# Retention's backward part: another order of the steps on every engine

### Which function is being tuned?

```python
def step(state, inp):                                   # one chunk of 128 positions, all 8 heads
    qi, ki, vi = inp
    inner = jnp.einsum('bhcd,bhed->bhce', qi, ki) * decay_in
    inner = jnp.einsum('bhce,bhev->bhcv', inner, vi)
    cross = jnp.einsum('bhcd,bhdv->bhcv', qi * q_decay, state)
    new_state = state * chunk_decay + jnp.einsum('bhcd,bhcv->bhdv', ki * k_decay, vi)
    return new_state, inner + cross

ret = _rms(forward + backward)                          # over the 128 values of a head
o_b = silu(g_r) * ret
```

### What was edited?

Each step of the backward pass gets a number, its turn, in units of a tile. Each engine's list is its steps sorted by tile number plus turn. The PSUM groups are numbered in the sorted order too. What each step computes is the same.

```diff
-    groups2 = [("Q", 0), ("G", 0), ("TK", 0), ("T2", 0)]
-    for i_ in range(16):
-        groups2 += [("A", i_), ("Q", i_ + 1), ("P", i_), ("U", i_), ("G", i_ + 1), ("O", i_ - 1), ("TK", i_ + 1), ("T2", i_ + 1)]
-    groups2 = [(k_, i_) for k_, i_ in groups2 if 0 <= i_ < (15 if k_ == "U" else 16)] + [("O", 15)]
+    TURN2 = {'k2b': -2.5, 'qr2': -1.75, 'gs': -1.55, 'Q': -1.2, 'snap': -1.1, 'sg': -1.05, 'G': -1.0, 'TK': -0.9, 'U': -0.9, 'qkt': -0.9, 'qprod': -0.85, 'q2f': -0.45, 'T2': -0.35, 'q2t': -0.3, 'pow': -0.25, 'sadd': -0.25, 'y2': -0.2, 'A': -0.2, 'P': -0.15, 'sqo': -0.1, 'ad': -0.05, 'rr': 0.3, 'y1': 0.5, 'ob': 1.35, 'O': 1.4}
+
+    def steps2(*kinds):
+
+        return [(kind, i) for _, i, kind in sorted((i + TURN2[kind], i, kind) for kind in kinds for i in range(16)
+                                                   if not (i == 15 and kind in ("U", "sadd", "gs", "k2b")) and (i or kind != "snap"))]
+
+    groups2 = steps2("Q", "G", "TK", "T2", "A", "P", "U", "O")
...
     def pe_p2(pe):
         def free2(*e):
 
             n = place2[e] - 4
             if n >= 0:
-                pe.wait_ge(TAKEN2[groups2[n][0]], groups2[n][1])
+                kind, i = groups2[n]
+                if kind == "P":
+                    pe.wait_ge("sqo", i)
+                pe.wait_ge(TAKEN2[kind], i)
+            else:
+                pe.wait_ge(*[("kprod", 15), ("vcopy2", 31), ("sadd_f", 14), ("sadd_f", 13)][n + 4])
...
-            if t == 15:
-                queries(0)
             if t >= 1:
                 forward_update(t - 1)
...
+        for kind, i in groups2:
+            if kind == "O":
+                turned_outputs(pe, free2, i)
+            else:
+                steps[kind](i)
```

More of the change, by code:

```diff
@@ L1240, in build_nc @@
     LEAD = 5
-    groups2 = [("Q", 0), ("G", 0), ("TK", 0), ("T2", 0)]
-    for i_ in range(16):
-        groups2 += [("A", i_), ("Q", i_ + 1), ("P", i_), ("U", i_), ("G", i_ + 1), ("O", i_ - 1), ("TK", i_ + 1), ("T2", i_ + 1)]
-    groups2 = [(k_, i_) for k_, i_ in groups2 if 0 <= i_ < (15 if k_ == "U" else 16)] + [("O", 15)]
+    TURN2 = {'k2b': -2.5, 'qr2': -1.75, 'gs': -1.55, 'Q': -1.2, 'snap': -1.1, 'sg': -1.05, 'G': -1.0, 'TK': -0.9, 'U': -0.9, 'qkt': -0.9, 'qprod': -0.85, 'q2f': -0.45, 'T2': -0.35, 'q2t': -0.3, 'pow': -0.25, 'sadd': -0.25, 'y2': -0.2, 'A': -0.2, 'P': -0.15, 'sqo': -0.1, 'ad': -0.05, 'rr': 0.3, 'y1': 0.5, 'ob': 1.35, 'O': 1.4}
[3 more added lines that the diff above has]
+    groups2 = steps2("Q", "G", "TK", "T2", "A", "P", "U", "O")
+    assert groups2[-1] == ("O", 15)
     place2 = {e: n for n, e in enumerate(groups2)}
@@ L1326, in pool_p2, with roots @@
                 decayed("f", i - LEAD - 1)
[L1327 to L1342, removed]
+        def roots(i):
             pool.wait_ge("rr2", i)
@@ L1346, in pool_p2, with normed @@
             p.tensor_tensor(out=rr2[:, i, :], in0=rr2[:, i, :], in1=half_t[:], op=ALU.pow).then_inc(*C.inc("r2", i))
+        def normed(i):
             pool.wait_ge("r2", i)
@@ L1352, in pool_p2 @@
                             op=ALU.mult).then_inc(*C.inc("y2", i))
+        for kind, i in steps2("gs", "qr2", "k2b", "y2", "pow"):
+            if kind == "gs":
+                decayed("b", i)
+            elif kind == "qr2":
+                query_sum(i)
+            elif kind == "k2b":
+                keys_back(i)
+            elif kind == "pow":
+                roots(i)
+            else:
+                normed(i)
+                if i == 8:
+                    pool.wait_ge("TK_ps", 8)
+                    pool_weights4(pool, 0)
+        pool.wait_ge("TK_ps", 15)
+        pool_weights4(pool, 1)
+        pool.wait_ge("T2_ps", 15)
+        pool_weights4(pool, 2)
     def pe_p2(pe):
@@ L1358, in free2 @@
             if n >= 0:
-                pe.wait_ge(TAKEN2[groups2[n][0]], groups2[n][1])
+                kind, i = groups2[n]
[4 more added lines that the diff above has]
+                pe.wait_ge(*[("kprod", 15), ("vcopy2", 31), ("sadd_f", 14), ("sadd_f", 13)][n + 4])
         def queries(i):
             free2("Q", i)
-            if i == 0:
-                pe.wait_ge("kprod", 15)
             pe.wait_ge("w_q2", "in")
@@ L1369, in gates @@
             free2("G", i)
-            if i == 0:
-                pe.wait_ge("vcopy2", 31)
             pe.wait_ge("w_g2", "in")
@@ L1379, in turned_pairs @@
             free2("TK", i)
-            if i == 0:
-                pe.wait_ge("sadd_f", 14)
             pe.wait_ge("qr2", i)
@@ L1391, in turned_queries @@
             free2("T2", i)
-            if i == 0:
-                pe.wait_ge("sadd_f", 13)
             pe.wait_ge("q2", i)
@@ L1427, in pe_p2, with scores @@
                     mm_group(pe, bank(2 + half), [(h_own[:, k, tile2(t)], wv2[:, k, hs]) for k in range(8)]).then_inc(*C.inc("V2_ps", 2 * t + half))
-            if t == 15:
-                queries(0)
             if t >= 1:
                 forward_update(t - 1)
[L1432 to L1436, removed]
+        def scores(i):
             free2("A", i)
@@ L1444, in pe_p2, with outputs @@
             m.then_inc(*C.inc("A_ps", i))
-            if i < 15:
-                queries(i + 1)
+        def outputs(i):
+            t = 15 - i
             free2("P", i)
@@ L1456, in pe_p2, with backward_update @@
             m.then_inc(*C.inc("P_ps", i))
[L1457 to L1470, removed]
+        def backward_update(i):
+            free2("U", i)
+            pe.wait_ge("k2b", i)
+            for h in range(8):
+                m = pe.e.matmul(pair2("U", i)[64:128, h * 128:(h + 1) * 128], lhsT=k2d[i % 2][:, h, :], rhs=OBt[:, 15 - i, h, :],
+                                start=True, stop=True)
+            m.then_inc(*C.inc("U_ps", i))
+        steps = {"Q": queries, "G": gates, "TK": turned_pairs, "T2": turned_queries, "A": scores, "P": outputs, "U": backward_update}
+        for kind, i in groups2:
+            if kind == "O":
+                turned_outputs(pe, free2, i)
+            else:
+                steps[kind](i)
     def turned_outputs(pe, free2, i):
@@ L1495, in gate, with pairs_turned @@
             a.activation(out=SG2[i % 2][:], in_=heads2(pair2("G", i)), func=AF.Silu).then_inc(*C.inc("sg", i))
-        def turned(i):
+        def pairs_turned(i):
             act.wait_ge("TK_ps", i)
@@ L1501, in turned, with queries_turned @@
             a.copy(out=QKT[i % 2][:], in_=pair2("TK", i)[:]).then_inc(*C.inc("qkt", i))
+        def queries_turned(i):
             act.wait_ge("T2_ps", i)
@@ L1521, in act_p2, with squares @@
                 snap("f", t, t)
-        gate(0)
-        turned(0)
-        for i in range(16):
+        def squares(i):
             act.wait_ge("P_ps", i)
             a.activation(out=Sst[:, 15 - i, :, :], in_=heads2(pair2("P", i)), func=AF.Square, scale=float(128.0 ** -0.5)).then_inc(*C.inc("sqo", i))
[L1527 to L1534, removed]
+        steps = {"sg": gate, "qkt": pairs_turned, "q2t": queries_turned, "sqo": squares, "ob": output}
+        for kind, i in steps2("sg", "qkt", "q2t", "sqo", "ob", "snap"):
+            if kind == "snap":
+                snap("b", i, 15 - i)
+            else:
+                steps[kind](i)
     def dve_p2(dve):
@@ L1587, in dve_p2, with decayed_scores @@
                                 op=ALU.mult).then_inc(*C.inc("k2f", t))
-            if t == 15:
-                query_products(0)
             if t >= 1:
                 new_state("f", t - 1, ps4[2 + (t - 1) % 2])
-        decayed_queries(0)
-        for i in range(16):
+        def decayed_scores(i):
             dve.wait_ge("A_ps", i)
@@ L1601, in dve_p2, with gated @@
                             in1=Dt[:].rearrange("p (q a) c -> p a q c", a=2), op=ALU.mult).then_inc(*C.inc("ad", i))
-            if i < 15:
-                query_products(i + 1)
-                new_state("b", i, pair2("U", i))
+        def gated(i):
             dve.wait_ge("sqo", i)
@@ L1609, in dve_p2, with square_sums @@
             v.tensor_tensor(out=y12[:], in0=heads2(pair2("P", i)), in1=SG2[i % 2][:], op=ALU.mult).then_inc(*C.inc("y1", i))
-            if i < 15:
-                decayed_queries(i + 1)
+        def square_sums(i):
+            dve.wait_ge("sqo", i)
             v.tensor_reduce(out=rr2[:, i, :], in_=Sst[:, 15 - i, :, :], op=ALU.add, axis=AXX).then_inc(*C.inc("rr2", i))
+        steps = {"qprod": query_products, "q2f": decayed_queries, "ad": decayed_scores, "y1": gated, "rr": square_sums}
+        for kind, i in steps2("qprod", "q2f", "ad", "y1", "rr", "sadd"):
+            if kind == "sadd":
+                new_state("b", i, pair2("U", i))
+            else:
+                steps[kind](i)
     END2 = 15
```

### What does the profiler show before the change?

How to read it: one execution, slowest core, us unless ns; L and a number is a source line. 1 busy time by engine, 2 the same in 40 slices (tenths; PEclk the granted TensorE clock), 3 DMA queues, 4 the chain that set the end, 5 groups by cost and what they waited for, 6 DMA issues and landing times.

```text
span 2244.4 us, 48596 instructions; the slowest of 8 cores (2224.4 to 2244.4 us)
## 1 busy us (share of the span) xinstructions
PE 2066.5 (92%) x18202; PEld 1141.0 (51%) x18202; DVE 923.8 (41%) x1385; ACT 1338.8 (60%) x1862; POOL 689.8 (31%) x833
## 2 busy tenths in 40 slices
PE   4875799999999999999998988879998899999998
PEld 4663455565556555655654444444443344444444
DVE  7896641424153324423134456643333512313214
ACT  3776799999999999989994345542212311010110
POOL 3784266102552025340002557740000010110110
PEclk9996999999999999999999999989999999999999
DMA  9792553535463545474246100142205242451537
GB/s 144 103 134 35 133 97 35 104 33 98 54 105 49 86 63 78 71 86 86 21 123 133 20 1 1 17 80 34 49 1 103 66 38 29 47 51 17 52 32 171
DMA packets 230852, 150.20 MB, mean 67 GB/s; under 512 B 174160, under 2 KB 205408, under 8 KB 229856
## 3 DMA queue, kind: packets, MB, share of 16 engines
q0 software_dynamic: 202064, 81.28, 31.9%
q1 hardware_dynamic: 28560, 65.80, 9.8%
HBM read 219.14 MB, written 8.66 MB: 101 GB/s over the span
## 4 chain that ended last, share of the span: by engine, by line
PE 67%; ACT 8%; DVE 7%; DMA 6%; POOL 6%; issue 5%; SPq 0%; ACTq 0%; DVEq 0%; POOLq 0%
PE psum L82 32%; PE psum L1023 17%; PE psum L1036 9%; ACT pt L1052 5%; PE psum L998 4%; PE psum L1006 3%; DMA xgb<-xT 2%; POOL gS L1300 2%; DMA xs<-xT 1%; POOL rr L1346 1%; PE psum L983 1%; DMA rkb<-rkd 1%; POOL OBt L1351 1%; ACT pt L1049 1%; DMA yT<-f 1%
## 5 line engine op out<-in xcount | busy, mean ns | idle before, releaser
L1052 ACT ACTIVATE pt<-psum 128x1024 bf16<-128x1024 f32 x819 | 791.9, 1097 | 15.8 <-PE psum L1023 15.0
L1036 PEld LDWEIGHTS psum<-Vp,pt 128*128 128x128 bf16 x8192 | 380.6, 97 | 240.3 <-issue 9.5
L1036 PE MATMUL psum<-Vp,pt 128*128 128x65 bf16 x8192 | 411.6, 193 | 5.3 <-issue 4.3
L1023 PE MATMUL psum<-OA,Kh 96*128 96x512 bf16 x1024 | 309.4, 383 | 3.4 <-DVE Kh L1072 3.3
L1023 PE MATMUL psum<-QTodd,Kh 96*128 96x512 bf16 x1024 | 304.6, 377 | 7.2 <-ACT pt L1052 0.6
L1868 ACT ACTIVATE f<-psum 128x512 f32<-128x512 f32 x88 | 52.6, 598 | 350.8 <-PE psum L82 350.8
L82 PE MATMUL psum<-x1n,wgu 128*128 128x512 bf16 x960 | 209.7, 380 | 0.0
L1072 DVE SCALAR_TENSOR_TENSOR Kh<-psum,gg,rkb 64x512 bf16<-64x512 f32 x128 | 95.1, 743 | 161.4 <-PE psum L983 160.7
L1881 DVE TENSOR_TENSOR actT<-psum,f 128x512 bf16<-128x512 f32 x88 | 60.9, 692 | 238.0 <-PE psum L82 238.0
L82 PE MATMUL psum<-actT,wdn 128*128 128x512 bf16 x704 | 152.4, 379 | 0.0
L82 PEld LDWEIGHTS psum<-x1n,wgu 128*128 128x128 bf16 x960 | 94.2, 98 | 114.2 <-issue 1.9
(11 more groups left out here) (252 smaller groups left out, 3031.0 us busy)
## 6 DMA issues: line engine op xcount, KB each, us to landing
rkb<-rkd SPq DMA_DIRECT2D x64, 512.0 KB, 4.2
xgb<-xT POOLq DMA_DIRECT2D x32, 512.0 KB, 10.4
xs<-xT SPq DMA_DIRECT2D x64, 256.0 KB, 3.3
xk<-xT POOLq DMA_DIRECT2D x48, 256.0 KB, 5.0
xw<-xR POOLq DMA_DIRECT2D x48, 256.0 KB, 5.4
yT<-f SPq DMA_DIRECT2D x32, 256.0 KB, 3.9
wgu<-wgu POOLq DMA_DIRECT2D x30, 256.0 KB, 6.2
wvp<-wvall POOLq DMA_DIRECT2D x10, 512.0 KB, 9.3
```

The lines of the kernel that those rows point to most:

```text
L1023: m = pe.e.matmul(half3(n, i), lhsT=Kh2[h % 2][:, kt * 128:(kt + 1) * 128], rhs=QT(h)[0:96, qb * TB:(qb + 1) * TB], start=True, stop=True)
L1036: m = pe.e.matmul(PO3[:, j * 128:j * 128 + 65], lhsT=pt4[n % 4][:, i * 512 + j * 128:i * 512 + (j + 1) * 128], rhs=Vp[:, kt, h % 2, 0:65], ...
L1052: a.activation(out=pt4[n % 4][:], in_=psum[:, at:at + 1024], func=AF.Exp).then_inc(*C.inc("exp", n))
```

### How long did it take before?

| what | value |
|---|---|
| time, median of 3 | 2238.86 us |
| profiled execution: time; span of its slowest core | 2245.93 us; 2244.4 us |
| backward pass in it | about 1308 to 1497 us of the span |
| busy in 1350 to 1400 us (50 us) | PE 42.56, DVE 31.35, ACT 25.36, POOL 36.41 us |
| granted TensorE clock in 1350:1400, 1400:1450, 1450:1480, 1480:1490, 1490:1500 | 0.97, 0.93, 1.00, 0.67, 0.50 |
| POOL per tile, mean of each | `gs` 1.93, `qr2` 1.27, `k2b` 1.05, epsilon 0.24, pow 1.67, `y2` 1.90 us |
| DVE per tile | `ad` 1.22, `qprod` 0.69 + 0.42 + 0.42, `sadd` 1.23, `y1` 1.23, `q2` two of about 0.6 from start to start, `rr2` 1.21 us |
| ACT per tile | six steps of 1.01 to 1.04 us |

### What was predicted before the run?

A VectorE-GpSimd ring was taken to bound a backward tile at 11.2 us, falling to 9.4. Fifteen periods save 27 us, the last tile 1.2, the start loses about 0.5: about -27 us, so 2212 us, range 2204 to 2226.

### Did it help?

Change in run time: -0.78%.

The changed kernel took 2222.47 us (median of 20 runs) beside 2242.3 us of the kernel before in the same comparison; the ratio is 0.9922, 95% interval 0.9904 to 0.994. The two medians hold all runs of each kernel, and the ratio the fast ones alone, as both kernels have a slower state on one or both halves of the chip. A ratio of 0.9922 is 17.5 us less at 2242 us (13.5 to 21.5 by the interval). The profiled execution took 2233.33 us, its slowest core 2231.8 us.

A forecast was written before the change was run, and what follows sets the result against it.

The forecast's parts named there:

- this ring: Backward pass, VectorE and GpSimd: gs, sadd, y1, q2, rr2, epsilon, pow, y2 set 11.2 us a tile; the change removes gs and sadd.
- the size of the period after: Backward pass: a tile was to take 9.4 us after the change, in place of 11.2 us.
- the longest new ring: Backward pass, through TensorE and ScalarE: 9.1 us, or 9.2 with Q(i+2) behind A; taken as 9.4 for the clock.
- fifteen periods: Backward pass: fifteen periods of 11.2 less 9.4 us were to save 27 us.
- nothing is added: Backward pass: the change reorders gs, sadd, rr2 and y1 and was said to add nothing; q2 was counted at 1.2 us.
- a ring of sqo, rr2, y1, q2, sadd and ad: Backward pass: this chain was put at 8.7 us a tile, just below the longest new ring.
- The rings it priced: Backward pass, through TensorE and ScalarE: 9.1 us by sg, qkt, A and ad; 9.0 through ob and q2t; 9.2 with Q(i+2) behind A.
- TensorE's work: Backward pass: TensorE was said to work about 8.5 us a tile, not filling the 11.2 us.
- The way to a slower kernel: Backward pass: bank pairs and GpSimd lists couple engines more tightly; 11.6 us a tile, kernel 2245 us; chance of slower 0.03.
- The start: Start of the backward pass: about 0.5 us lost, as Q(0) moves behind the last forward update.
- The end: Last tile of the backward pass: 1.2 us gained, as y1 is no longer ahead of rr2 there.
- The later weight requests: Weight requests made later have some 24 us until the weights are needed; nothing was counted for them.

### Why was the prediction right, and where it was off?

The forecast was 2212 us with a range of 2204 to 2226 us; 2222.47 us was measured, inside the range, and the direction was right. The gain is 17.5 us where 27 were forecast.

**Main cause of the gain: gs and sadd left the ring between VectorE and GpSimd.** A ring is a chain of steps that leads from a tile to the same step of the next one; its length is the least that a tile can take. In the kernel before, a tile took 11.2 us because gs (GpSimd's decayed old state) stood behind y2 (GpSimd's normed output), sadd (VectorE's new state) waited for gs, and y1, q2, rr2 (gated output, decayed queries, sums of squares, all VectorE), pow (GpSimd's root) and y2 followed. The prediction named this ring and said that the change opens it. That is shown: sadd waited 32.1 us for gs in the pass before, and after the change the trace lists no wait of it for gs, the period fell from 11.16 to 10.10 us (15.9 us over 15 periods), and with gs alone put back behind y2 the changed kernel took 1.023 of the kernel before in place of 0.992. No run moved gs alone in the kernel before, so what rr2 ahead of y1 and the other moves add to the gain is not shown.

**The step that failed is the size of the period after.** The prediction worked out 9.1 to 9.2 us for the longest new ring and took 9.4; the measured period is 10.1, so that the term "fifteen periods" gave 15.9 us and not 27. It put the time that VectorE needs for q2 (twice 0.6 us) in from a tile of the trace before in which no GpSimd instruction ran beside it, and wrote that nothing is added. In the new order q2 falls beside gs, k2b (decayed keys) and the epsilon step of GpSimd, and they take turns: q2 takes 2.5 us from start to start where it took 1.2. The trace before held the sign of it, in the first tile of the pass: there the halves of q2 took 1.38 and 2.38 us beside k2b and gs. The binding ring is then sadd 1.2, Q (query matmuls) and its latency 1.8, P (output matmuls) until its squares start 1.2, squares 1.0, rr2 and y1 with a latency 2.4, q2 2.5: 10.1 us. The prediction had this order of steps nowhere as a ring of its own: it had a ring of sqo, rr2, y1, q2, sadd and ad at 8.7 us, with q2 at 1.2. Read off the steady tiles of three kernels, this ring changes in one part only, and its length is the period (us, from start to start):

| kernel | squares to q2 | q2 to sadd | sadd to the next squares | sum |
|---|---|---|---|---|
| changed kernel | 3.39 | 2.50 | 4.25 | 10.14 |
| k2b moved ahead of qr2 | 3.39 | 1.66 | 4.25 | 9.30 |
| q2 as copies with one SBUF input | 3.39 | 1.30 | 4.25 | 8.94 |

That this exclusion is the cause and not the order of the work is shown from three sides. With q2 as copies that have one SBUF input, of the same 0.68 us, the period fell to 8.97 us and the kernel to 0.984 of the kernel before; the same edit in the kernel before gave 1.0001. With k2b alone moved ahead of qr2 and so away from q2, the period fell to 9.38 us and the kernel to 0.986. (These are means over fifteen periods, with the longer one of the weight request in them.) With a second k2b put beside q2 in the kernel before, into time in which GpSimd was idle, the kernel took 1.0076.

The Trainium skill, "SBUF — State Buffer", section "Who interferes with whom", states that a VectorE instruction with two SBUF inputs and a GpSimd instruction that reads SBUF contend, and that one with at most one SBUF input outside the two-port modes does not. The traces agree on both: q2 as a product took 1.02 and 1.53 us there, as a copy 0.68 us, and y1, with one input in PSUM, took 1.22 us beside gs.

**The rings it priced.** It had worked out 9.1 to 9.2 us through TensorE and ScalarE, without the exclusion, and with the exclusion lifted the mean period was 8.97. That the two lie close is in part luck: the ring that set those 8.9 us is again the one in the table, which the prediction hadn't priced, and its own rings must be shorter than it had them. TensorE's work, put at about 8.5 us a tile, is 9.5 by the trace before (42.56 busy of 50 us, at 11.16 us a tile) and 8.7 by the one after (43.07 of 50, at 10.1).

**The way to a slower kernel** that the prediction named was that bank pairs and GpSimd's list couple the engines more tightly, so that a tile takes 11.6 us. The kernel didn't get slower, but such coupling is part of the 10.1 us. Q waits for sadd, which has to read the bank pair that Q takes over (0.32 us in the tile shown), and that closes the ring. GpSimd's qr2 waited 1.0 us a tile for VectorE's qprod, and gs stands behind qr2; the first half of q2 ended 0.55 us behind the end of gs in nearly every tile, so the end of gs held q2, not its own start alone. No run took either wait away.

**The start** (from the last forward update to the first squares) was sized at +0.5 us and came to +2.1 us. This step too was mis-sized. Q(0), the query matmuls of the first tile, now runs behind the last forward update, and qr2(0), GpSimd's rotary sum, which waits for VectorE's products of Q(0), began 4.07 us after the start of that update's matmuls where it had begun 1.67 us after it: 2.4 us. Core 1, first the kernel before, then the changed one:

```profile
1308.03 0.63 PE L1408 MATMUL psum<-OBt,k2d 128*64 128x128 bf16 x8
1309.70 1.26 POOL L1307 TENSOR_TENSOR Qr<-ka,kb 128x512 bf16<-128x512 f32 x1 [3.39 <-DVE kb L1546]
```

```profile
1310.48 0.63 PE L1417 MATMUL psum<-OBt,k2d 128*64 128x128 bf16 x8
1314.55 1.27 POOL L1312 TENSOR_TENSOR Qr<-ka,kb 128x512 bf16<-128x512 f32 x1 [2.19 <-DVE kb L1552]
```

The collision isn't the reason of the loss at the start, as both kernels have it there: q2 of the first tile took 3.7 us from its start to its end in both (1.38 and 2.38 us before, 2.23 and 1.52 after, the halves overlapping a little), TensorE then waited 2.3 and 2.4 us for it, and the Q matmuls of the next tile took 3.47 and 3.41 us in place of 1.9, at a granted clock of 0.57 in 1316:1320 before and 0.66 in 1320:1325 after. **The end** (from the last squares to the last O) was sized at -1.2 us and came to -1.6 us. **The later weight requests** at the end, which the prediction put at nothing, cost nothing that the trace shows: from the last matmuls of O to the end of the span, core 1 took 747.3 us before and 747.6 us after. The request in the middle of the pass, which the prediction didn't mention, did cost something: the one period that it falls into took 11.0 to 12.2 us in the cores where the others took 10.14, as it moved out of a gap of GpSimd to a place ahead of qr2.

### What carries over to other kernels?

Before steps are moved against each other on VectorE and GpSimd, list which VectorE instructions take both inputs from SBUF, and see what GpSimd will run beside them in the new order: their durations from the old trace hold only for the old neighbours. Look in the old trace for a place where they already meet, here the first tile, where q2 took 3.7 us and not 1.3. The sign of the exclusion in a profile is a duration that differs between instructions of one form, with the ends of both engines' instructions in single file; busy time hides it, as being shut out counts as busy. An instruction with one input in PSUM, or GpSimd work moved into another gap, avoids it, and here one number in the order of the steps was worth another 14 us. Look also at which engine frees the PSUM banks that a group takes over: here that wait closed the ring.

### What did the runs show of the hardware that was not expected?

GpSimd's long pow on 8 elements a partition doesn't shut VectorE out for its whole time. In the changed kernel with gs put back behind y2, it ran beside both halves of q2:

```profile
1409.05 1.67 POOL L1337 TENSOR_TENSOR rr<-rr,half_t 128x8 f32<-128x8 f32 x1
...
1409.55 0.68 DVE L1568 TENSOR_TENSOR Q<-Qr,qdf 128x512 bf16<-128x512 bf16 x1
...
1410.15 0.69 DVE L1569 TENSOR_TENSOR Q<-Qr,qdb 128x512 bf16<-128x512 bf16 x1
```

The pow had begun 0.5 us before q2 and ended 0.5 us after the first half, and both took their undisturbed time. The other way round it was held: where it began 0.1 us behind the start of a first half (other tiles of the same kernel) it took 2.12 us in place of 1.67, and where it began 0.3 us behind the start of a second half (the kernel with k2b moved) 1.88 us, while q2 kept its 0.68. The epsilon step, also of 8 elements a partition, took 0.56 us behind q2 in place of 0.24. So in these runs gs with 1024 elements a partition and k2b with 512 held q2 until their end, and this pow didn't, though it lasts longer than k2b. That it is the number of elements that decides was not tested. The Trainium skill, "SBUF — State Buffer", section "SBUF: two separate sides", states that whichever instruction starts first gets the shared pair "for the whole instruction"; gs and k2b agree with that, this pow doesn't, and the measurement decides.

A second effect, of TensorE, came with the longest ring, that of the same kernel with gs put back: with waits of 4 to 6 us a tile for sadd, the mean granted clock was 0.85 and 0.81 in two stretches of 50 us (1 is 2.4 GHz), and eight query matmuls, which take 1.9 us in the changed kernel, took over 3.
